# A hybrid decoder layer on 8 cores: other operands for small VectorE instructions, and weights stored earlier as bf16

## The chip, the cores and the metric

One Trainium2 chip, all 8 cores, one launch. Each core takes two of the 16 sequences; no core talks to another. The time is that of the slowest core, in microseconds (us), the median of several executions. The engines are TensorE (PE), VectorE (DVE), ScalarE (ACT), GpSimd (POOL) and SyncE (SP), the last of which only starts transfers here.

## What is computed

One layer of a decoder, cut to what matters here:

```python
h, u = x, rms_norm(x, norm_mix_pre) * (1 + sc1) + sh1      # x is (16, 2048, 1024)
proj = u @ w_in                                            # q, k, v | dq, dk, dv, z, beta, a | gates
# (A) attention, window 128, in blocks of 128 queries x 256 keys, 8 heads
scores = q @ k.T / 8 + bias                                # masked outside the band
m = maximum(max(scores, axis=-1), sink)
p = exp(scores - m); probs = p / (sum(p) + exp(sink - m)); y_attn = probs @ v
# (B) causal depthwise conv of width 4 over dq, dk, dv, silu, then the chunked delta rule
y_dn = gated_deltanet(silu(causal_depthwise_conv(dqkv, dn_conv_w)), ...)
y = (sigmoid(ga) * (y_attn @ wa) + sigmoid(gd) * (y_dn @ wd)) @ w_out
h = h + g1 * rms_norm(y, norm_mix_post)
# FFN: up-projection, causal depthwise conv of width 3, GELU(gate) * value, down-projection
u = rms_norm(h, norm_ffn_pre) * (1 + sc2) + sh2
gate, val = split(causal_depthwise_conv(u @ w_up, ffn_conv_w))
y = (gelu(gate) * val) @ w_down
h = h + g2 * rms_norm(y, norm_ffn_post)
```

## The kernel before

**Tiles and stages.** A core walks over 8 tiles of 512 tokens, four per sequence. A tile goes through the first norm (`xA` to `xT`), the projections with the DeltaNet conv (`q`, `k`, `v`, `cvP`, `z`), attention (`at`) in four blocks `b` of 128 tokens, the delta rule (`dn`), the gates (`ma`, `md`), the output projection (`wo`), the second norm (`pnA` to `pnT`), 22 pairs `pr` of the up-projection (`up`; `two` is 0 for the gate and 1 for the value) and the down-projection (`dw`). The mixer of tile t+1 runs between the steps of the FFN of tile t. Each engine works through a fixed order, a list of steps with times written out in the code (`PLACES_OF`, `HEAD_OF`), which the change doesn't touch; the transfers' places in the orders of SP and POOL follow from it and from `_how`. Only the orders and semaphores tie the engines: `Sig.up(mark)` counts a semaphore up at a named mark, `Sig.at(mark, n)` is what others wait for.

**PSUM banks.** `BANK` gives each step its bank of 512 float32 columns. `take(bank, freed)` on TensorE waits for what the last user of the bank named as freed, and notes what the next must wait for.

**FFN border.** A causal conv needs the last two columns of the tile before. ScalarE writes `acc = w2 * p` over all 512 columns (L1479, for the value L1484) and keeps the last two in `hff`; POOL turns them into the border's share `cff`. VectorE adds the shifted products from PSUM, one column back (L1831) and two columns back (L1833, for the value L1836), and at the end of a pair adds `cff` to columns 0 and 1 of gate and value in one instruction (L1839). POOL adds the value's product of one column back (L2047) and multiplies GELU(gate) by the value (L2039). GELU (L1493) and L2047 wait for L1839 (mark `h`). TensorE takes the banks back after L1833 and L1836.

**Conv halo.** The same with width 4: ScalarE L1339, three products on VectorE (L1641) per group of 128 channels `c`, and for each pair of groups one instruction adds `cdn` to columns 0 to 2 (L1645); SiLU (L1352) waits for it.

**Scores.** For each block there are four score steps of two heads each (TensorE L1028): VectorE adds the bias from PSUM into `sc` (L1676), takes the negated row maximum into `nm` (L1680) and the minimum with the negated sink (L1682); at the fourth, L1687 subtracts `nsink` from `nm` into `es`. ScalarE's exponentials (L1372) wait for L1682. TensorE takes the bank back after L1676.

**Norm after the FFN.** ScalarE leaves the sums of squares of both halves in `p2_ss`; VectorE adds them and a constant (L1809; after the mixer it is L1807, on one operand), POOL takes the power -1/2 (L2026), VectorE scales (L1822, L1823), POOL adds the residual (L2033). L1738 is a small VectorE instruction of the delta rule that reads PSUM and SBUF.

**Weights.** They lie as float32 in HBM (`wts`), cut into 33 units of 0.5 to 1 MB each in bf16. Each use of a unit takes the next of 4 slots `wring`. `_how` says how: "cast", a load by POOL's queue that converts float32 to bf16 (L1865); "keep", the same, after which SP stores the slot into `wsc` (L2095); "load", SP loads the bf16 copy (L2091). A slot is refilled after its unit was used, and after its store has landed. `kept` is the tile in which a unit is stored: tiles before it cast, tiles after it load.

Of the kernel before, what the change touches and what calls it, by code (L numbers as in the profile page):

```python
# [563 lines left out]
def _how(u):  # L564

    t, n = u
    kept = 1 + NAMES.index(n) % 3
    return "cast" if t < kept else "keep" if t == kept else "load"
# [48 lines left out]
def build_program():  # L617
# [24 lines left out]
    with contextlib.ExitStack() as st:  # L642
# [118 lines left out]
        def sig(name, *marks):  # L761
            return Sig(sem(name), list(marks))
# [37 lines left out]
        V_cv = sig("v_cv", "a0", "a1", "a2", "b0", "b1", "b2", "h")  # L800
# [25 lines left out]
        P_up, A_up, V_up = sig("p_up", "g", "v"), sig("a_up", "g", "v"), sig("v_up", "g1", "g0", "v0", "h")  # L826
# [57 lines left out]
        def _(pe):  # L884
# [126 lines left out]
            def at(t, b, i_):  # L1011
# [3 lines left out]
                if i_ < 4:  # L1015
                    n = SC_NO["at", t, b, i_]
                    p = take(bank, V_sc.at("b", n))
# [183 lines left out]
            def up(t, pr, two):  # L1201
# [3 lines left out]
                if two:  # L1205
                    p = take(BANK["up", t, pr, 1], V_up.at("v0", n), A_up.at("v", n))
                else:
                    p = take(BANK["up", t, pr, 0], V_up.at("g0", n), A_up.at("g", n))
# [23 lines left out]
        def _(act):  # L1232
# [96 lines left out]
            def cvP(t, c):  # L1329
# [9 lines left out]
                fn(out=cvp[(c // 2) % 3][:, c % 2, :], in_=p, func=AF.Copy, scale=vc(V_DNC, 36 + c))  # L1339
                fn(out=hdn[:, c, :], in_=p[:, T - 3:T], func=AF.Copy).then_inc(*A_cv.up("c"))  # L1340

            def cvS(t, c):
                w.wait_ge(*V_cv.at("h", t * 6 + c // 2))
# [125 lines left out]
            def up(t, pr, two):  # L1469
# [3 lines left out]
                if two == 0:  # L1473
# [5 lines left out]
                    fn(out=acc[:, 0, :], in_=p, func=AF.Copy, scale=vc(V_FFC, 88 + pr))  # L1479
                    fn(out=hff[:, pr, :], in_=p[:, T - 2:T], func=AF.Copy).then_inc(*A_up.up("g"))  # L1480
                else:
                    ch = NPAIR + pr
                    w.wait_ge(*P_up.at("v", n))
                    fn(out=acc[:, 1, :], in_=p, func=AF.Copy, scale=vc(V_FFC, 88 + ch))  # L1484
# [20 lines left out]
        def _(dve):  # L1505
# [126 lines left out]
            def cvP(t, c):  # L1632
# [4 lines left out]
                for jt in range(3):  # L1637
                    sh = 3 - jt
                    if jt:
                        w.wait_ge(*V_cv.at(f"{ab}{jt - 1}", n // 2))  # L1640
                    stt(out=acc[:, c % 2, sh:T], in0=p[:, 0:T - sh], scalar=vc(V_DNC, jt * 12 + c), in1=acc[:, c % 2, sh:T], op0=ALU.mult, op1=ALU.add).then_inc(*V_cv.up(f"{ab}{jt}"))  # L1641
                if c % 2:
                    w.wait_ge(*V_cv.at("b2", n // 2))
                    w.wait_ge(*G_cd.at("d8", t))
                    tt(out=acc[:, :, 0:3], in0=acc[:, :, 0:3], in1=cdn[:, c - 1:c + 1, :], op=ALU.add).then_inc(*V_cv.up("h"))  # L1645
# [16 lines left out]
            def at(t, b, i_):  # L1662
                g = t * NB + b
                nk = 128 if first_of(t) and b == 0 else 256
                if i_ < 4:
# [10 lines left out]
                    tt(out=sc[i_ % 2][:, :, 0:nk], in0=v3(ps[BANK["at", t, b, i_]], 2, 256)[:, :, 0:nk], in1=bias[:, 2 * i_:2 * i_ + 2, 256 - nk:256],  # L1676
# [513 lines left out]
```

## Time and profile before

| | us |
|---|---|
| median of 3 runs | 2607.89 |
| lowest, highest | 2601.81, 2643.04 |
| the profiled execution | 2595.61 |
| its span, first to last instruction, slowest core (4) | 2594.1 |
| spans of the 8 cores | 2581.2 to 2594.1 |
| busy on core 4: TensorE, VectorE, ScalarE, POOL | 2239.4, 1716.2, 1440.4, 1285.0 |

The profile is of one execution, of its slowest core. The stretches shown below run from the first L1836 of one tile's up-projection to that of the next: each holds the FFN of one tile and the mixer of the next. The mean of an instruction that sometimes has to stand inside its engine contains that time. A wait in the list of waits is idle time of an engine before an instruction, put down to what came last. Times in the views of order are us from the start of the span.

### The profile page before, as it was taken

How to read it: one execution, taken by the hardware profiler on the slowest of the kernel's cores; microseconds unless marked ns; L12 is line 12 of the kernel's file. 1: busy time of each engine (PE TensorE's matmuls, PEld its weight loads, DVE VectorE, ACT ScalarE, POOL GpSimd, SP SyncE). 2: the span in 40 equal slices, each digit the busy share in tenths (PEclk: the TensorE clock that was granted, in tenths of full speed). 3: DMA queues.
4: the chain of work that ended last, by engine and by line, in shares of the span. 5: the costliest groups of instructions: out<-in, count | busy, mean ns of one | idle time of the engine just before them, and what ended most of it. 6: DMA issues, size and time to landing. Idle time of an engine off the chain costs nothing.

```text
span 2594.1 us, 47933 instructions; the slowest of 8 cores (2581.2 to 2594.1 us)
## 1 busy us (share of the span) xinstructions
PE 2239.4 (86%) x14138; PEld 1199.4 (46%) x14138; DVE 1716.2 (66%) x2974; ACT 1440.4 (56%) x3216; POOL 1285.0 (50%) x1262
## 2 busy tenths in 40 slices
PE   2765887898889997999979998999989998998796
PEld 1334534454344544555445554555445554554342
DVE  1564557856587666976698666966688667965372
ACT  1453446744478445764468545764478445763371
POOL 0242236653466535663466625663366525653463
PEclk9777997999989998999989998999989998998898
DMA  9823573578947877475635543334523343233342
GB/s 172 168 53 69 104 133 71 93 141 189 188 82 156 183 184 181 115 159 176 194 108 171 159 157 140 107 119 139 183 84 125 133 163 116 99 118 118 130 155 81
DMA packets 60439, 351.25 MB, mean 135 GB/s; under 512 B 6899, under 2 KB 8092, under 8 KB 33308
## 3 DMA queue, kind: packets, MB, share of 16 engines
q1 hardware_dynamic: 44204, 241.44, 27.0%
q0 software_dynamic: 15984, 106.75, 24.3%
q8 instruction: 123, 2.02, 0.3%
q14 instruction: 128, 1.05, 0.1%
HBM read 406.64 MB, written 48.26 MB: 175 GB/s over the span
## 4 chain that ended last, share of the span: by engine, by line
PE 52%; DVE 21%; issue 12%; DMA 6%; ACT 4%; POOL 2%; DVEq 1%; ACTq 0%; POOLq 0%; SPq 0%
PE ps L963 23%; PE ps L1221 11%; DVE rA L1641 3%; DMA wr<-wts 2%; DVE nm L1680 2%; DVE rA L1676 2%; PE ps L1171 2%; DVE rF L1831 2%; DVE rF L1836 2%; PE ps L945 1%; PE ps L953 1%; DMA rN<-selc 1%; PE ps L1106 1%; DVE rN L1762 1%; PE ps L1120 1%
## 5 line engine op out<-in xcount | busy, mean ns | idle before, releaser
L963 PE MATMUL ps<-uT,wr 128*128 128x512 bf16 x4928 | 1137.2, 381 | 37.0 <-DVE rF L1833 11.5
L963 PEld LDWEIGHTS ps<-uT,wr 128*128 128x128 bf16 x4928 | 467.6, 98 | 570.4 <-issue 74.0
L1221 PE MATMUL ps<-wr,rH 128*128 128x512 bf16 x1408 | 324.1, 379 | 1.1 <-ACT rF L1488 0.6
L2047 POOL TENSOR_TENSOR rF<-rF 128x511 f32<-128x511 f32 x176 | 223.7, 1271 | 173.1 <-DVE rF L1839 146.8
L2039 POOL TENSOR_TENSOR rH<-rF 128x512 bf16<-128x512 f32 x176 | 223.9, 1273 | 103.0 <-ACT rF L1493 92.7
L1641 DVE SCALAR_TENSOR_TENSOR rA<-ps,vec,rA 128x509 f32<-128x509 f32 (+2 forms) x288 | 213.9, 747 | 67.8 <-ACT hdn L1340 47.2
L1221 PEld LDWEIGHTS ps<-wr,rH 128*128 128x128 bf16 x1408 | 133.8, 98 | 140.9 <-issue 2.6
L1762 DVE TENSOR_TENSOR rN<-ps,mk 128x512 bf16<-128x512 f32 x192 | 130.0, 684 | 66.1 <-PE ps L1106 65.6
L2033 POOL TENSOR_TENSOR xh<-xh,rH 128x1024 f32<-128x1024 f32 x64 | 151.6, 2369 | 37.3 <-DVE rH L1819 31.5
L1479 ACT ACTIVATE rF<-ps,vec 128x512 f32<-128x512 f32 x176 | 121.6, 691 | 69.1 <-POOL rH L2039 46.9
L1418 ACT ACTIVATE rN<-ps 128x512 bf16<-128x512 f32 x160 | 93.5, 599 | 111.5 <-PE ps L1116 111.4
L2021 POOL TENSOR_TENSOR rH<-rH 128x512 bf16<-128x512 f32 x64 | 73.7, 1155 | 158.2 <-DVE rH L1798 141.7
L1836 DVE SCALAR_TENSOR_TENSOR rF<-ps,vec,rF 128x510 f32<-128x510 f32 x176 | 130.5, 741 | 27.0 <-ACT rF L1488 26.5
L1484 ACT ACTIVATE rF<-ps,vec 128x512 f32<-128x512 f32 x176 | 121.6, 691 | 44.5 <-PE ps L963 43.5
L1831 DVE SCALAR_TENSOR_TENSOR rF<-ps,vec,rF 128x511 f32<-128x511 f32 x176 | 130.9, 744 | 20.5 <-ACT hff L1480 19.3
L1833 DVE SCALAR_TENSOR_TENSOR rF<-ps,vec,rF 128x510 f32<-128x510 f32 x176 | 131.6, 748 | 18.3
L1372 ACT ACTIVATE rA<-rA,nm 128x256 bf16<-128x256 f32 (+1 forms) x256 | 125.9, 497 | 31.0 <-DVE nm L1682 27.6
L1198 PE MATMUL ps<-wr,rH 128*128 128x512 bf16 x512 | 120.4, 391 | 11.9 <-DMA wr<-wts 4.9
L1488 ACT ACTIVATE rF<-ps,vec 128x511 f32<-128x511 f32 x176 | 123.2, 700 | 2.5 <-POOL rF L2047 2.5
L2011 POOL TENSOR_TENSOR rN<-rN,half 128x4 f32<-128x4 f32 x32 | 32.9, 1027 | 184.6 <-DVE rN L1782 184.6
L1493 ACT ACTIVATE rF<-rF 128x512 f32<-128x512 f32 x176 | 111.0, 637 | 20.8 <-DVE rF L1839 20.5
L1865 POOL DMA_DIRECT2D wr<-wts x99 | 58.8, 594 | 127.1 <-PE ps L1171 49.9
(218 smaller groups left out, 4174.9 us busy)
## 6 DMA issues: line engine op xcount, KB each, us to landing
wr<-wts POOLq DMA_DIRECT2D x65, 1024.0 KB, 11.6
wr<-wsc_up SPq DMA_DIRECT2D x54, 1024.0 KB, 5.3
wr<-wts POOLq DMA_DIRECT2D x31, 768.0 KB, 8.9
wr<-wsc_dn SPq DMA_DIRECT2D x22, 1024.0 KB, 5.2
xnb<-x SPq DMA_DIRECT2D x32, 512.0 KB, 7.9
xh<-x SPq DMA_DIRECT2D x32, 512.0 KB, 6.4
out<-xh SPq DMA_DIRECT2D x32, 512.0 KB, 5.1
wr<-wsc_ma SPq DMA_DIRECT2D x21, 768.0 KB, 4.5
```

Of the source, the lines that this page charges most:

```text
L963: i = mm(out=p, lhsT=wu[:, kc, c0:c0 + 128], rhs=uT[t % 2][:, kc, :], start=kc == 0, stop=kc == KC - 1)
L1221: i = mm(out=p, lhsT=hidT[:, fc, blk(b)], rhs=wd[:, f, :], start=fc == 0, stop=fc == NPAIR - 1)
L1372: i = fn(out=P[:, h, 0:nk], in_=sc[i_ % 2][:, e, 0:nk], func=AF.Exp, bias=nm[g % 2][:, h:h + 1], accum_out=den[g % 2][:, h:h + 1])
L1488: fn(out=fft[pr % 2][:, 1:T], in_=p[:, 0:T - 1], func=AF.Copy, scale=vc(V_FFC, 44 + ch)).then_inc(*A_up.up("v"))
L1641: stt(out=acc[:, c % 2, sh:T], in0=p[:, 0:T - sh], scalar=vc(V_DNC, jt * 12 + c), in1=acc[:, c % 2, sh:T], op0=ALU.mult, op1=ALU.add).then ...
L1762: tt(out=S["Z"], in0=pb(f"y{l}"), in1=mk[:, l, :].unsqueeze(1).to_broadcast([128, 4, 128]), op=ALU.mult).then_inc(*VD.up(f"z{l}"))
L1831: stt(out=acc[:, 0, 1:T], in0=p[:, 0:T - 1], scalar=vc(V_FFC, 44 + pr), in1=acc[:, 0, 1:T], op0=ALU.mult, op1=ALU.add).then_inc(*V_up.up(" ...
L1833: stt(out=acc[:, 0, 2:T], in0=p[:, 0:T - 2], scalar=vc(V_FFC, pr), in1=acc[:, 0, 2:T], op0=ALU.mult, op1=ALU.add).then_inc(*V_up.up("g0"))
L1836: stt(out=acc[:, 1, 2:T], in0=p[:, 0:T - 2], scalar=vc(V_FFC, NPAIR + pr), in1=acc[:, 1, 2:T], op0=ALU.mult, op1=ALU.add).then_inc(*V_up.u ...
L2033: tt(out=xh[:, b, :], in0=xh[:, b, :], in1=yt[n % 2], op=ALU.add).then_inc(*G_po.up("x"))
L2039: tt(out=hidT[:, pr, :], in0=ffp[pr % 3][:, 0, :], in1=ffp[pr % 3][:, 1, :], op=ALU.mult).then_inc(*G_hid.up("h"))
L2047: tt(out=acc, in0=acc, in1=fft[pr % 2][:, 1:T], op=ALU.add).then_inc(*G_up.up("v"))
```

## The change

Four small sums get other operands, and one constant of the plan of transfers changes.

- **FFN border.** ScalarE writes only columns 2 to 511. VectorE computes columns 0 and 1 as `p * w2 + cff`, one instruction for the gate (`gh`) and one for the value (`h`). The gate's product of two columns back comes first, then the border, then the product of one column back. GELU waits for `g1` (the gate's last), the banks come free after `g1` and `h`.
- **Conv halo.** Likewise, per group instead of per pair, after the first of the three products; SiLU of a group waits for that group's last product.
- **Score maximum.** The reduction writes into columns 0 and 1 of the score bank, the minimum reads them from there; the bank comes free after the minimum (`m`) and no longer after the addition of the bias (`b`).
- **Sum of partial squares.** One operand becomes a pointer scalar.
- **`kept`** is 1 or 2 instead of 1, 2 or 3: a unit is cast in tile 0 or in tiles 0 and 1, and stored in tile 1 or 2.

The value's ScalarE copy (L1484) is cut to columns 2 to 511 like the gate's, and POOL's halo step waits for `b2`; these lines are left out.

```diff
@@ _how
-    kept = 1 + NAMES.index(n) % 3
+    kept = 1 + NAMES.index(n) % 2
...
-        V_cv = sig("v_cv", "a0", "a1", "a2", "b0", "b1", "b2", "h")
+        V_cv = sig("v_cv", "a0", "ah", "a1", "a2", "b0", "bh", "b1", "b2")
...
-                    p = take(bank, V_sc.at("b", n))
+                    p = take(bank, V_sc.at("m", n))
...
-                    p = take(BANK["up", t, pr, 1], V_up.at("v0", n), A_up.at("v", n))
+                    p = take(BANK["up", t, pr, 1], V_up.at("h", n), A_up.at("v", n))
...
-                    p = take(BANK["up", t, pr, 0], V_up.at("g0", n), A_up.at("g", n))
+                    p = take(BANK["up", t, pr, 0], V_up.at("g1", n), A_up.at("g", n))
...
-                fn(out=cvp[(c // 2) % 3][:, c % 2, :], in_=p, func=AF.Copy, scale=vc(V_DNC, 36 + c))
+                fn(out=cvp[(c // 2) % 3][:, c % 2, 3:T], in_=p[:, 3:T], func=AF.Copy, scale=vc(V_DNC, 36 + c))
...
-                w.wait_ge(*V_cv.at("h", t * 6 + c // 2))
+                w.wait_ge(*V_cv.at("ab"[c % 2] + "2", t * 6 + c // 2))
...
-                    fn(out=acc[:, 0, :], in_=p, func=AF.Copy, scale=vc(V_FFC, 88 + pr))
+                    fn(out=acc[:, 0, 2:T], in_=p[:, 2:T], func=AF.Copy, scale=vc(V_FFC, 88 + pr))
...
-                w.wait_ge(*V_up.at("h", n))
+                w.wait_ge(*V_up.at("g1", n))
...
                 for jt in range(3):
                     sh = 3 - jt
                     if jt:
-                        w.wait_ge(*V_cv.at(f"{ab}{jt - 1}", n // 2))
+                        w.wait_ge(*V_cv.at(f"{ab}{jt - 1}" if jt > 1 else ab + "h", n // 2))
                     stt(out=acc[:, c % 2, sh:T], in0=p[:, 0:T - sh], scalar=vc(V_DNC, jt * 12 + c), in1=acc[:, c % 2, sh:T], op0=ALU.mult, op1=ALU.add).then_inc(*V_cv.up(f"{ab}{jt}"))
-                if c % 2:
-                    w.wait_ge(*V_cv.at("b2", n // 2))
-                    w.wait_ge(*G_cd.at("d8", t))
-                    tt(out=acc[:, :, 0:3], in0=acc[:, :, 0:3], in1=cdn[:, c - 1:c + 1, :], op=ALU.add).then_inc(*V_cv.up("h"))
+                    if jt == 0:
+                        w.wait_ge(*G_cd.at("d8", t))
+                        stt(out=acc[:, c % 2, 0:3], in0=p[:, 0:3], scalar=vc(V_DNC, 36 + c), in1=cdn[:, c, :], op0=ALU.mult, op1=ALU.add).then_inc(*V_cv.up(ab + "h"))
 
             def cvN(t, c):
                 n8 = t * 8 + c
...
                             w.wait_ge(*A_cs.at("s", t * 12 + 11))
                         if g > 1:
                             w.wait_ge(*A_es.at("e", g - 2))
-                    tt(out=sc[i_ % 2][:, :, 0:nk], in0=v3(ps[BANK["at", t, b, i_]], 2, 256)[:, :, 0:nk], in1=bias[:, 2 * i_:2 * i_ + 2, 256 - nk:256],
+                    p = ps[BANK["at", t, b, i_]]
+                    tt(out=sc[i_ % 2][:, :, 0:nk], in0=v3(p, 2, 256)[:, :, 0:nk], in1=bias[:, 2 * i_:2 * i_ + 2, 256 - nk:256],
                        op=ALU.add).then_inc(*V_sc.up("b"))
                     w.wait_ge(*V_sc.at("b", n))
                     h = slice(2 * i_, 2 * i_ + 2)
-                    dve.tensor_reduce(out=nm[g % 2][:, h], in_=sc[i_ % 2][:, :, 0:nk], axis=AX.X, op=ALU.max, negate=True).then_inc(*V_sc.up("r"))
+                    dve.tensor_reduce(out=p[:, 0:2], in_=sc[i_ % 2][:, :, 0:nk], axis=AX.X, op=ALU.max, negate=True).then_inc(*V_sc.up("r"))
                     w.wait_ge(*V_sc.at("r", n))
-                    tt(out=nm[g % 2][:, h], in0=nm[g % 2][:, h], in1=nsink[:, h], op=ALU.min).then_inc(*V_sc.up("m"))
+                    tt(out=nm[g % 2][:, h], in0=p[:, 0:2], in1=nsink[:, h], op=ALU.min).then_inc(*V_sc.up("m"))
                     if i_ == 3:
                         if g > 1:
                             w.wait_ge(*V_av.at("d", g - 2))
...
                 if kind == "pw":
                     ts(out=r[:, :], in0=pw_ss[:, b:b + 1], scalar1=1.0 / D, scalar2=4 * RMS_EPS, op0=ALU.mult, op1=ALU.add).then_inc(*V_pv.up("v"))
                 else:
-                    stt(out=r[:, :], in0=p2_ss[:, 0, b:b + 1], scalar=D * RMS_EPS, in1=p2_ss[:, 1, b:b + 1], op0=ALU.add, op1=ALU.add).then_inc(*V_pv.up("v"))
+                    ts(out=r[:, :], in0=p2_ss[:, 0, b:b + 1], scalar1=p2_ss[:, 1, b:b + 1], scalar2=D * RMS_EPS, op0=ALU.add, op1=ALU.add).then_inc(*V_pv.up("v"))
 
             def post(kind, t, b):
                 n = PO_NO[kind, t, b]
...
                 acc, p = ffp[pr % 3], ps[BANK["up", t, pr, two]]
                 if two == 0:
                     w.wait_ge(*A_up.at("g", n))
+                    stt(out=acc[:, 0, 2:T], in0=p[:, 0:T - 2], scalar=vc(V_FFC, pr), in1=acc[:, 0, 2:T], op0=ALU.mult, op1=ALU.add).then_inc(*V_up.up("g0"))
+                    w.wait_ge(*G_cf.at("f3", t))
+                    stt(out=acc[:, 0, 0:2], in0=p[:, 0:2], scalar=vc(V_FFC, 88 + pr), in1=cff[:, pr, :], op0=ALU.mult, op1=ALU.add).then_inc(*V_up.up("gh"))
+                    w.wait_ge(*V_up.at("gh", n))
                     stt(out=acc[:, 0, 1:T], in0=p[:, 0:T - 1], scalar=vc(V_FFC, 44 + pr), in1=acc[:, 0, 1:T], op0=ALU.mult, op1=ALU.add).then_inc(*V_up.up("g1"))
-                    w.wait_ge(*V_up.at("g1", n))
-                    stt(out=acc[:, 0, 2:T], in0=p[:, 0:T - 2], scalar=vc(V_FFC, pr), in1=acc[:, 0, 2:T], op0=ALU.mult, op1=ALU.add).then_inc(*V_up.up("g0"))
                 else:
                     w.wait_ge(*A_up.at("v", n))
                     stt(out=acc[:, 1, 2:T], in0=p[:, 0:T - 2], scalar=vc(V_FFC, NPAIR + pr), in1=acc[:, 1, 2:T], op0=ALU.mult, op1=ALU.add).then_inc(*V_up.up("v0"))
-                    w.wait_ge(*V_up.at("v0", n))
                     w.wait_ge(*G_cf.at("f3", t))
-                    tt(out=acc[:, :, 0:2], in0=acc[:, :, 0:2], in1=cff.rearrange("p (two r) k -> p two r k", two=2)[:, :, pr, :], op=ALU.add).then_inc(*V_up.up("h"))
+                    stt(out=acc[:, 1, 0:2], in0=p[:, 0:2], scalar=vc(V_FFC, 88 + NPAIR + pr), in1=cff[:, NPAIR + pr, :], op0=ALU.mult, op1=ALU.add).then_inc(*V_up.up("h"))
 
             def dw(t, b):
                 w.wait_ge(*P_dw.at(f"02{b}", t))
```

## Rows read from the trace of the kernel before

**Rows 1.** The windows view, core 4: start:end, length, busy us by engine, clock, DMA

```profile
435.80:748.70 312.90, 276.32 (x1737) 147.90 (x1735) 210.56 (x368) 179.72 (x399) 170.66 (x174) 0.95 0.70 141
748.70:1050.90 302.20, 273.15 (x1752) 146.21 (x1751) 211.82 (x367) 182.25 (x408) 164.81 (x165) 0.97 0.68 158
1050.90:1341.60 290.70, 267.40 (x1731) 143.73 (x1730) 217.61 (x369) 176.61 (x402) 161.17 (x157) 0.96 0.61 162
```

**Rows 2.** VectorE's instructions by form, costliest first: busy us, mean ns, idle us before

```profile
L1839 DVE TENSOR_TENSOR rF<-rF,cff 128x4 f32<-128x4 f32 x176 | 82.3, 468 | 19.6 <-DVE rF L1836 2.3
L1680 DVE TENSOR_REDUCE nm<-rA 128x2 f32<-128x512 f32 x120 | 82.3, 686 | 13.5 <-DVE rA L1676 1.4
...
L1682 DVE TENSOR_TENSOR nm<-nm,nsink 128x2 f32<-128x2 f32 x128 | 62.1, 485 | 13.4
...
L1822 DVE SCALAR_TENSOR_TENSOR rH<-rF,por,g2w 128x512 f32<-128x512 f32 x32 | 29.8, 932 | 2.5 <-POOL por L2026 2.4
...
L1809 DVE SCALAR_TENSOR_TENSOR por<-p2ss 128x1 f32<-128x1 f32 x32 | 19.6, 613 | 31.6 <-ACT jk L1467 31.5
L1645 DVE TENSOR_TENSOR rA<-rA,cdn 128x6 f32<-128x6 f32 x48 | 18.8, 392 | 5.9 <-DVE rA L1641 1.7
...
L1687 DVE TENSOR_TENSOR es<-nm,nsink 128x8 f32<-128x8 f32 x32 | 9.9, 310 | 3.3
```

**Rows 3.** Single lines: count, ns min/median/max of one, first and last start

```profile
L1839 DVE TENSOR_TENSOR rF<-rF,cff x176: 162/165/2086, 436.7 to 2535.6; 128x4 f32<-128x4 f32 x176
...
L1682 DVE TENSOR_TENSOR nm<-nm,nsink x128: 160/162/2751, 133.6 to 2284.3; 128x2 f32<-128x2 f32 x128
...
L1807 DVE TENSOR_SCALAR por<-pwss x32: 140/154/154, 375.9 to 2443.3; 128x1 f32<-128x1 f32 x32
...
L1738 DVE TENSOR_TENSOR rN<-ps,rN x32: 149/160/164, 163.4 to 2332.8; 128x4 f32<-128x4 f32 x32
...
L1831 DVE SCALAR_TENSOR_TENSOR rF<-ps,vec,rF x176: 731/749/751, 433.9 to 2532.5; 128x511 f32<-128x511 f32 x176
```

**Rows 4.** Order of time, core 4, conv stage: start us, us, engine, line, operands

```profile
1839.14 2.36 POOL L2033 TENSOR_TENSOR xh<-xh,rH 128x1024 f32<-128x1024 f32 x1
...
1839.29 2.23 DVE L1645 TENSOR_TENSOR rA<-rA,cdn 128x6 f32<-128x6 f32 x1
```

**Rows 5.** TensorE's waits, whole span: for whom, us, times, longest

```profile
PE ps L1028 <- DVE rA L1676: 11.7, 7, 3.9
PE ps L963 <- DVE rF L1833: 11.5, 12, 2.4
...
PE ps L1054 <- DVE rA L1676: 10.6, 5, 2.6
```

**Rows 6.** Order of time, VectorE, fourth score of a block

```profile
1609.55 1.58 DVE L1682 TENSOR_TENSOR nm<-nm,nsink 128x2 f32<-128x2 f32 x1
1611.24 0.17 DVE L1687 TENSOR_TENSOR es<-nm,nsink 128x8 f32<-128x8 f32 x1
```

**Rows 7.** Order of time, POOL and VectorE, norm after the FFN

```profile
1480.31 2.35 POOL L2033 TENSOR_TENSOR xh<-xh,rH 128x1024 f32<-128x1024 f32 x1
1480.50 2.18 DVE L1809 SCALAR_TENSOR_TENSOR por<-p2ss 128x1 f32<-128x1 f32 x1
...
1482.67 0.74 DVE L1822 SCALAR_TENSOR_TENSOR rH<-rF,por,g2w 128x512 f32<-128x512 f32 x1
```

**Rows 8.** Order of time, TensorE, at the first scores of a tile

```profile
1612.88 0.59 PE L1054 MATMUL ps<-identb,rA 128*128 128x128 bf16 x4 [2.63 <-DVE rA L1676]
1614.60 0.58 PE L1078 MATMUL ps<-identb,dvT 128*128 128x128 bf16 x4 [1.13 <-DVE rN L1725]
```

**Rows 9.** POOL's casting weight loads in the three stretches of rows 1

```profile
L1865 POOL DMA_DIRECT2D wr<-wts x31: 530/593/639, 444.1 to 714.4; - x31
...
L1865 POOL DMA_DIRECT2D wr<-wts x24: 527/593/639, 762.1 to 1016.4; - x24
...
L1865 POOL DMA_DIRECT2D wr<-wts x13: 593/617/639, 1066.3 to 1290.5; - x13
```

More of the change, by code:

```diff
@@ L825, in build_program @@
         V_pv, V_po, G_pr, G_po = sig("v_pv", "v"), sig("v_po", "y"), sig("g_pr", "r"), sig("g_po", "x")
-        P_up, A_up, V_up = sig("p_up", "g", "v"), sig("a_up", "g", "v"), sig("v_up", "g1", "g0", "v0", "h")
+        P_up, A_up, V_up = sig("p_up", "g", "v"), sig("a_up", "g", "v"), sig("v_up", "g0", "gh", "g1", "v0", "h")
         A_ge, G_up, G_hid = sig("a_ge", "g"), sig("g_up", "v"), sig("g_hid", "h")
@@ L1483, in up @@
                     w.wait_ge(*P_up.at("v", n))
-                    fn(out=acc[:, 1, :], in_=p, func=AF.Copy, scale=vc(V_FFC, 88 + ch))
+                    fn(out=acc[:, 1, 2:T], in_=p[:, 2:T], func=AF.Copy, scale=vc(V_FFC, 88 + ch))
                     fn(out=hff[:, ch, :], in_=p[:, T - 2:T], func=AF.Copy)
@@ L1897, in cd @@
                 if t:
-                    w.wait_ge(*V_cv.at("h", t * 6 - 1))
+                    w.wait_ge(*V_cv.at("b2", t * 6 - 1))
                 else:
```

## The prediction

> **What bounds the kernel now.** I read the times of the cores first, then the busy time by stretch, then the forms of VectorE's instructions, then who waits for whom, and last the order of time in four short places. TensorE sets the pace: in a steady tile (the stretch from 1050.9) it is busy 267 of 290.7 us [rows 1]. VectorE is next, 218 us there, ScalarE has 177. So nothing freed on VectorE counts unless TensorE stood waiting for it; the 23 us that TensorE leaves idle in a steady tile are the most that can be won there. The two stretches before it are longer, 312.9 and 302.2 us [rows 1].
>
> The reader is to see one more thing, in the mean against the median. The four instructions that the change replaces work on 1 to 6 columns and cost 392 to 613 ns in the mean [rows 2], but the median of L1839 is 165 and of L1682 162 ns, with maxima of 2086 and 2751 [rows 3]. A small instruction that sometimes takes 2 us is standing, not working. What holds it is in the order of time: POOL's L2033 runs from 1839.14 for 2.36 us, and L1645, begun at 1839.29, ends with it [rows 4]. All four read two operands from SBUF while POOL reads SBUF. L1807 (one operand) never exceeded 154 ns, L1738 (PSUM and SBUF) never 164 [rows 3].
>
> **The change, part by part.**
>
> *Stalls removed.* Mean less median, times the count [rows 2, 3]: L1839 176 x (468 - 165) = 53.3 us; L1682 128 x (485 - 162) = 41.3; L1645, priced as L1839, 48 x (392 - 165) = 10.9; L1809, priced as L1807's 154, 32 x (613 - 154) = 14.7. The sum is 120 us of VectorE, 15 a tile.
>
> *Work added.* FFN border: 352 instructions for 176; conv halo: 96 for 48. Each reads PSUM columns and one SBUF operand, as L1738 does, so 0.16 us (never under 0.149 nor over 0.164 [rows 3]): 224 more x 0.16 = 36 us. VectorE is busy 120 - 36 = 84 us less.
>
> *FFN.* Stalls of 53 us go, 176 x 0.16 = 28 us come: 25 net. Behind the border on VectorE come the products of the next pair (L1831), which read PSUM and do not stand (751 ns at most [rows 3]), so this time is truly freed. But POOL, whose work held the port, is also the border's consumer, and could not have started sooner. GELU now waits for the gate only; ScalarE has room for it [rows 1]. TensorE waited for the gate's bank 12 times, 11.5 us in all [rows 5]; otherwise the up-projection runs at TensorE's own pace. I let a quarter of the 25 count: 6 us won, bounds 0 and 25.
>
> *Conv.* A stall of 2.23 us [rows 4] has ScalarE's SiLU behind it. Of the 10.9 us, the 48 additional instructions take back 7.7; but the stalls lie together on the path and the added ones are spread. I take 5 us won, from -8 (the added ones on the path, the stalls off it) to 11.
>
> *Score maximum.* The maximum is written to columns 0 and 1 of the score bank. No row shows VectorE writing PSUM; nearest are L1680 into SBUF at 686 ns [rows 2], and L1738, which reads PSUM for the price of SBUF [rows 3]. I take no difference; at worst 0.1 us on 128, 13 us of VectorE. L1682 then costs 0.16. Part of its stall goes nowhere: after the fourth score of a block L1687 follows at once, also with two SBUF operands. At 1609.55 L1682 stood 1.58 us and L1687 then took 0.17 [rows 6]; with L1682 let through, L1687 stands until the same moment. One score in four is such, and with long stalls; of 41 us I count 26 as freed, and 10 of these as won, for the stage where TensorE waits for VectorE. Bounds 0 and 26.
>
> *Sum of partial squares.* L1809 stood 2.18 us beside L2033; L1822 after it took 0.74 [rows 7], reads y2s and g2w, both SBUF, and will stand there instead. Its consumer is POOL, which was busy. I take 0; at best 14.7 us. The Trainium skill (SBUF — State Buffer, Who interferes with whom) says that a scalar operation on one SBUF tensor can enter a mode that takes the port shared with GpSimd; by that the new one-column form could stand as before. L1807, of that kind, was never over 154 ns [rows 3]. The sum is the same by both, since the stall is inherited.
>
> *The bank is held longer.* This is the price. TensorE may take a score bank only after L1682, no longer after L1676: 0.69 + 0.16 us and two hand-overs of about 0.10 (from the end of L1682 at 1611.13 to 1611.24 is one [rows 6]), 1.05 us later. TensorE waited 7 times at L1028 and 5 at L1054 for just that release [rows 5]: 12 x 1.05 = 12.6 us. Releases that are now just in time come on top: were a third of the 128 scores such, 45 us; all, 134. TensorE runs in order, so what is behind waits too. Against that, the 2.63 us wait at 1612.88 is followed by one of 1.13 for another instruction at 1614.60 [rows 8], which would swallow such a delay. I take 18 us, half swallowed: 9 us lost, bounds 0 and 45. The gate's bank comes free one small instruction later, 12 waits x 0.2 = 2 us [rows 5], the conv's and the value's banks about 1: 3 us lost.
>
> *Loads.* The edit of `kept` is no VectorE edit. Of 33 weight units, 17 (not 11) are stored in tile 1, 16 (not 11) in tile 2, none (not 11) in tile 3. POOL's casting loads fall from 99 to 82, SP's loads rise from 165 to 182, the stores stay 33. The stretches of 312.9, 302.2 and 290.7 us had 31, 24 and 13 such loads [rows 1, 9]: 11.5 us for the 11 loads from 13 to 24, 1.0 each, and 1.5 each from 24 to 31. By the code's order the second stretch's 24 become 20 and the first's 31 become 30: 4 x 1.0 + 1.5 = 5.5 us won. Against that, 11 stores move forward into tiles 1 and 2; a slot is refilled only after its store has landed, and on SP a store that waits for its unit holds the loads and the outputs queued behind it. No row prices that. I take 5 us won, from -3 to 8.
>
> **Sum.** Won: 6 + 5 + 10 + 0 + 5 = 26 us. Lost: 9 + 3 = 12. Net 14 us. The profiled execution took 2595.6 us (its span 2594.1, 1.5 around it), 12.3 under the median of 2607.9; so 2582 on its scale, 2594 against the median.
>
> The Trainium skill (VectorE: DVE Perf Modes, The TRN2 errata) speaks against the change: its table gives an operation from PSUM 62 cycles more than one from SBUF, an estimate of 65 ns on each of 576 small instructions, 37 us of VectorE; with a quarter on the path the net would be 5 us instead of 14. The trace has L1738 from PSUM at a median of 160 ns and L1839 from SBUF at 165 [rows 3]; the sum goes by the rows.
>
> **Rivals.**
> - *The bank decides (slower).* The later release meets a third of the scores and nothing swallows it: 45 lost instead of 9, so 22 us slower, 2630. For it: TensorE in order, 12 waits already there. Against: VectorE is earlier by the stalls it lost, and its releases with it. It turns the sign once 23 us of delay reach the end; 2% slower needs 75, over half of the 134. Chance 0.17, of which 0.05 beyond 2%.
> - *All freed time counts.* VectorE's 84 us less the 30 that are inherited (15 by L1687, 15 by L1822) are 54, with 5 from the loads and no bank loss 59 us: 2549. For it: at 1612.88 and 1614.60 TensorE's waits end on VectorE [rows 8]. Against: TensorE is busy 92% of a steady tile. Chance 0.08.
> - *The port is not freed.* If a pointer scalar counts as a second SBUF operand, the new forms stand too: the stalls stay, 36 us are added, a quarter on the path, and with the banks' 12 and the loads' 5 it is 16 us slower, 2624. Against: L1831 has just this form, and 176 of it lie between 731 and 751 ns [rows 3]. Chance 0.03.
> - *Hidden anyway.* Gains and losses cancel within 5 us: 2603 to 2613. Chance 0.22.
> - *The forecast's case:* 5 to 45 us faster, 2563 to 2603. Chance 0.50.
>
> The granted clock, 0.95 to 0.97 in these stretches [rows 1], moves each of them: 0.01 of a 291 us tile is up to 3 us. It follows how the waits fall; I give it no sign.
>
> **Range and chances.** 2562 to 2620 holds the forecast's case, the cancelling one and half of the bank's, 0.80. Within 2% (2555.7 to 2660.1), about what a measurement of this kernel can tell from no change, 0.88; faster 0.07, slower 0.05.
>
> **What would show it.** New border, halo and minimum at 0.16 us, mean like median; L1687 and L1822 with higher means than their 310 and 932 ns [rows 2]; TensorE's waits at L1028 and L1054 now for the minimum, and longer than 22 us in all; the second stretch some 4 us nearer to the third; VectorE busy 84 - 30 = 54 us less than now. I am wrong if the small instructions that read PSUM stand as well, if steady tiles get longer than 291 us, or if they fall under 285.

## The result, and the profile after

The changed kernel is about 1% faster: ratio 0.9898 to the kernel before, 95% interval 0.9862 to 0.9933, so 26.6 us (17 to 36) of 2607. Its profiled execution took 2576.17 us, against 2595.6 before. (The median of all its runs stands above that, since two of the four ran with one die at a lower clock; the ratio leaves those out.) That is inside the range, and about twice the gain that was forecast (14). It lies within 2% of before, to which the prediction gave 0.88.

VectorE's forms in the changed kernel: form, count, then busy us in all, mean ns of one, idle us just before them.

```profile
L1680 DVE TENSOR_REDUCE ps<-rA 128x2 f32<-128x512 f32 x120 | 83.4, 695 | 13.5 <-DVE rA L1676 1.4
...
L1840 DVE SCALAR_TENSOR_TENSOR rF<-ps,vec,cff 128x2 f32<-128x2 f32 x176 | 36.9, 210 | 0.0
L1833 DVE SCALAR_TENSOR_TENSOR rF<-ps,vec,cff 128x2 f32<-128x2 f32 x176 | 36.8, 209 | 0.0
L1822 DVE SCALAR_TENSOR_TENSOR rH<-rF,por,g2w 128x512 f32<-128x512 f32 x32 | 36.0, 1124 | 5.8 <-POOL por L2027 5.0 <-issue 0.4
...
L1682 DVE TENSOR_TENSOR nm<-ps,nsink 128x2 f32<-128x2 f32 x128 | 20.4, 160 | 13.7 <-DVE ps L1680 0.5
L1644 DVE SCALAR_TENSOR_TENSOR rA<-ps,vec,cdn 128x3 f32<-128x3 f32 x96 | 20.3, 211 | 0.0
L1687 DVE TENSOR_TENSOR es<-nm,nsink 128x8 f32<-128x8 f32 x32 | 18.5, 579 | 3.3
...
L1809 DVE TENSOR_SCALAR por<-p2ss 128x1 f32<-128x1 f32 x32 | 6.7, 209 | 32.9 <-ACT jk L1467 32.8
```

Against [rows 2] the reader is to see three things. The four means of 392 to 613 ns are gone. L1687 and L1822, which still read two operands from SBUF, rise from 310 to 579 and from 932 to 1124 ns. And the border and halo forms, with a pointer scalar, cost 210 ns and not the 160 of the forecast, though the idle time before them is zero where L1839 had 19.6 us.

Single lines of the changed kernel: ns min/median/max of one, first and last start.

```profile
L1833 DVE SCALAR_TENSOR_TENSOR rF<-ps,vec,cff x176: 203/209/216, 435.1 to 2515.3; 128x2 f32<-128x2 f32 x176
...
L1682 DVE TENSOR_TENSOR nm<-ps,nsink x128: 158/160/161, 130.5 to 2264.3; 128x2 f32<-128x2 f32 x128
...
L1809 DVE TENSOR_SCALAR por<-p2ss x32: 195/214/215, 575.4 to 2558.5; 128x1 f32<-128x1 f32 x32
...
L1687 DVE TENSOR_TENSOR es<-nm,nsink x32: 166/395/1825, 136.6 to 2264.6; 128x8 f32<-128x8 f32 x32
...
L1822 DVE SCALAR_TENSOR_TENSOR rH<-rF,por,g2w x32: 739/752/2689, 577.7 to 2560.8; 128x512 f32<-128x512 f32 x32
```

None of the new forms ever stood: the longest L1833 took 216 ns, where L1839 went up to 2086 [rows 3].

The stretches of [rows 1] after, on the slowest core (3), in the windows view:

```profile
436.40:753.30 316.90, 277.61 (x1735) 148.05 (x1734) 203.05 (x395) 179.30 (x399) 169.78 (x173) 0.95 0.70 149
753.30:1049.00 295.70, 271.45 (x1752) 145.90 (x1750) 201.93 (x396) 181.32 (x408) 161.56 (x162) 0.97 0.68 169
1049.00:1335.80 286.80, 267.68 (x1730) 144.40 (x1728) 200.85 (x397) 175.71 (x401) 156.56 (x150) 0.96 0.51 158
```

In the steady stretch VectorE is busy 201 us for 218, TensorE 267.7 for 267.4, and the tile is 3.9 us shorter. What was won is idle time of TensorE: over the whole span it is 2594.1 - 2239.4 = 354.7 us before and 2574.6 - 2240.5 = 334.1 after.

TensorE's waits in the changed kernel: for whom, us in all, times, longest.

```profile
PE ps L1028 <- DVE nm L1682: 17.0, 9, 4.1
...
PE ps L1054 <- DVE nm L1682: 8.2, 6, 1.7
...
PE ps L1120 <- DVE nm L1682: 6.5, 5, 1.5
...
PE ps L1082 <- DVE nm L1682: 5.1, 7, 1.7
PE ps L963 <- DVE rF L1835: 5.1, 10, 1.5
...
PE ps L1073 <- DVE nm L1682: 3.3, 5, 1.4
```

The held bank is there: TensorE now waits for the minimum, at L1028 and L1054 as in [rows 5] and at other lines too, while its waits for the gate's products at L963 fell from 11.5 to 5.1 us. A wait that [rows 5] leave out and the forecast does not price fell as well, in the delta rule (L1116, for the product of L1762). Before, and in the changed kernel:

```profile
PE ps L1116 <- DVE rN L1762: 12.7, 23, 0.9
```

```profile
PE ps L1116 <- DVE rN L1762: 6.2, 10, 1.2
```

Mean over the eight cores of the stretches between the first value products of two tiles (us), worked out from the starts of those products; "head" is all before the first. Each row is one profiled execution:

| kernel | head | 1 | 2 | 3 | 4 | 5 | 6 | 7 | rest |
|---|---|---|---|---|---|---|---|---|---|
| before | 432.5 | 313.4 | 300.9 | 290.5 | 291.8 | 291.4 | 289.0 | 247.0 | 132.4 |
| changed | 431.3 | 313.2 | 297.8 | 285.6 | 287.6 | 289.3 | 284.7 | 246.1 | 130.7 |
| all but `kept` | 432.6 | 309.7 | 297.8 | 284.4 | 287.9 | 289.4 | 284.9 | 245.7 | 132.1 |
| FFN alone | 433.8 | 311.9 | 300.6 | 287.8 | 288.4 | 289.1 | 287.2 | 245.9 | 132.3 |
| `kept` alone | 432.9 | 315.4 | 303.3 | 291.0 | 292.4 | 291.0 | 289.0 | 247.4 | 131.0 |
| all stored in tile 1 | 439.8 | 316.3 | 305.1 | 290.0 | 292.7 | 291.4 | 290.0 | 247.9 | 131.6 |
| sum of squares alone | 436.3 | 312.7 | 303.4 | 290.6 | 291.1 | 292.1 | 288.7 | 246.9 | 132.2 |

The changed kernel wins 2 to 5 us in each of stretches 3 to 6, 3 in stretch 2 and little before it. The last row, of an edit that gained nothing (experiment 8), is a gauge: from stretch 3 on it is within 0.7 us of before, but its head and stretch 2 are 3.8 and 2.5 us longer, so differences of that size there tell nothing.

### The profile page after: what moved, and what is told of

It is laid out like the page before. It is cut to its first block, busy times and chain, and to the rows that moved or that the text cites. A ratio compares the mean times of both kernels' runs of the same rounds, so it can differ in the third digit from the quotient of the medians.

```text
span 2574.6 us, 47980 instructions; the slowest of 8 cores (2556.9 to 2574.6 us)
## 1 busy us (share of the span) xinstructions
PE 2240.5 (87%) x14138; PEld 1204.6 (47%) x14138; DVE 1637.5 (64%) x3198; ACT 1436.8 (56%) x3216; POOL 1270.6 (49%) x1245
## 3 DMA queue, kind: packets, MB, share of 16 engines
q0 software_dynamic: 13536, 90.49, 21.1%
## 4 chain that ended last, share of the span: by engine, by line
PE 66%; DVE 12%; issue 8%; DMA 6%; ACT 4%; POOL 2%; DVEq 1%; POOLq 0%; ACTq 0%; SPq 0%
PE ps L963 32%; PE ps L1221 11%; DMA wr<-wts 3%; PE ps L1198 2%; PE ps L1171 2%; PE ps L1008 2%; DVE ps L1680 2%; PE ps L1185 2%; DVE rA L1676 2%; PE ps L1106 2%; PE ps L945 1%; PE ps L1120 1%; PE ps L953 1%; PE ps L1116 1%; PE ps L1082 1%
## 5 line engine op out<-in xcount | busy, mean ns | idle before, releaser
L963 PE MATMUL ps<-uT,wr 128*128 128x512 bf16 x4928 | 1138.7, 382 | 27.4 <-DVE rA L1641 6.2
L963 PEld LDWEIGHTS ps<-uT,wr 128*128 128x128 bf16 x4928 | 469.5, 98 | 559.1 <-issue 60.7
L1762 DVE TENSOR_TENSOR rN<-ps,mk 128x512 bf16<-128x512 f32 x192 | 130.1, 685 | 76.7 <-PE ps L1106 76.1
L1479 ACT ACTIVATE rF<-ps,vec 128x510 f32<-128x510 f32 x176 | 121.9, 693 | 73.3 <-POOL rH L2040 43.0
L1831 DVE SCALAR_TENSOR_TENSOR rF<-ps,vec,rF 128x510 f32<-128x510 f32 x176 | 131.0, 744 | 44.0 <-ACT hff L1480 43.2
L1838 DVE SCALAR_TENSOR_TENSOR rF<-ps,vec,rF 128x510 f32<-128x510 f32 x176 | 130.8, 743 | 37.4 <-ACT rF L1488 37.1
L1484 ACT ACTIVATE rF<-ps,vec 128x510 f32<-128x510 f32 x176 | 121.8, 692 | 42.6 <-PE ps L963 41.5
L1198 PE MATMUL ps<-wr,rH 128*128 128x512 bf16 x512 | 124.9, 401 | 12.1 <-POOL rH L2022 3.3
L1339 ACT ACTIVATE rA<-ps,vec 128x509 f32<-128x509 f32 x96 | 66.0, 688 | 106.2 <-PE ps L963 106.1
L2027 POOL TENSOR_TENSOR por<-por,half 128x1 f32<-128x1 f32 x64 | 39.0, 610 | 148.0 <-DVE por L1809 84.2
```

The lines of the kernel that those rows point to most:

```text
L963: i = mm(out=p, lhsT=wu[:, kc, c0:c0 + 128], rhs=uT[t % 2][:, kc, :], start=kc == 0, stop=kc == KC - 1)
L1198: i = mm(out=p[:, 512 * hf:512 * hf + 512], lhsT=m1[:, kc, blk(b)], rhs=wo_[:, kc, :], start=kc == 0, stop=kc == KC - 1)
L1762: tt(out=S["Z"], in0=pb(f"y{l}"), in1=mk[:, l, :].unsqueeze(1).to_broadcast([128, 4, 128]), op=ALU.mult).then_inc(*VD.up(f"z{l}"))
L1831: stt(out=acc[:, 0, 2:T], in0=p[:, 0:T - 2], scalar=vc(V_FFC, pr), in1=acc[:, 0, 2:T], op0=ALU.mult, op1=ALU.add).then_inc(*V_up.up("g0"))
L1838: stt(out=acc[:, 1, 2:T], in0=p[:, 0:T - 2], scalar=vc(V_FFC, NPAIR + pr), in1=acc[:, 1, 2:T], op0=ALU.mult, op1=ALU.add).then_inc(*V_up.u ...
```

## The experiments

Twelve kernels, each timed in five rounds against the kernel before on the same chip. Results are ratios with 95% intervals; the us are of 2605. Where a kernel has another part of the change alone, its diff is that part of the diff above.

**1. Only `kept`** (`% 3` to `% 2`).

> The kernel before with the edit of kept alone (units stored in tile 1 or 2; 82 casting loads on POOL's queue instead of 99). Theory (fewer casting loads help only where they are dense): the second stretch (FFN of tile 1, mixer of tile 2) gets 3 to 4 us shorter, the first 0 to 1.5, the steady stretches from tile 3 on nothing; in all 3 to 5 us of 2595, a ratio near 0.998. Rival A (the stores moved forward block slots and SP's queue): the first two stretches get longer, ratio over 1.001. Rival B (the loads carry most of the 1% gained): ratio near 0.992, steady stretches shorter too.

Measured 1.0012 [1.0002, 1.0022]: 3 us slower (1 to 6). The casting loads did fall as counted: the stretches of [rows 9] have 30, 20 and 6 in the changed kernel. But stretch 2 is not shorter (303.3 for 300.9 us, a difference that the table can't tell from none). The 5 us won are not there. The ratio is that of rival A (over 1.001), whose cause, blocked slots and a blocked queue, is not shown.

**2. All but `kept`.**

> The changed kernel with kept as before (99 casting loads). Theory: the steady stretches are as short as with the whole change (285 to 289 us against 290 to 292), the second stretch is 3 to 4 us longer than with it; 17 to 20 us faster than before, ratio near 0.993. Rival (the loads carry most): ratio near 0.998 and steady stretches as before.

Measured 0.9918 [0.9885, 0.9950]: 21 us faster (13 to 30). At least most of the gain is VectorE's. Its interval overlaps that of the whole change, so whether `kept` gives or takes beside the other edits isn't told. The second stretch was to be 3 to 4 us longer than in the changed kernel; it is 297.8 us in both.

**3. The hold alone**, stalls left in.

```diff
-                    p = take(bank, V_sc.at("b", n))
+                    p = take(bank, V_sc.at("m", n))
```

> The kernel before, with one wait moved: TensorE takes a score bank back after the minimum L1682 and not after L1676; maximum and minimum stay in SBUF with their stalls, so the hold is 1.05 us plus the stall longer. It prices the hold by itself. Theory (half of it swallowed by later waits): 5 to 15 us slower, ratio 1.002 to 1.006, 1 to 2 us in each steady stretch. Rival A (nothing swallowed): 30 us and more slower, ratio over 1.011. Rival B (all swallowed): ratio within 0.001 of 1.

Measured 1.0088 [1.0069, 1.0106]: 23 us slower (18 to 28), more than expected. TensorE's waits in it:

```profile
PE ps L1028 <- DVE nm L1682: 22.7, 9, 4.3
...
PE ps L1082 <- DVE nm L1682: 13.4, 7, 2.5
...
PE ps L1106 <- DVE nm L1682: 11.7, 6, 2.5
...
PE ps L1120 <- DVE nm L1682: 7.3, 5, 1.6
```

I added such rows (TensorE waiting for the bias addition or the minimum, at whatever line of its own) for each core. The mean of eight is 73.3 us, and 27.9 before: 45 more us of waits for 23 of time. In time, half of the added waiting is swallowed, as the forecast had it; what it had too low is the waits. (How the 23 us are made up is told behind experiment 12.)

**4. The score part alone** (maximum into PSUM, bank held).

> The kernel before with the score part alone: maximum to PSUM, minimum from PSUM, bank held to the minimum. Theory (about 10 us won by the stalls that are freed, about 9 lost by the hold): within 0.002 of 1; L1682 at 0.16 us in mean and maximum, L1687's mean up from 0.31 to 0.55 us or more by the stall it inherits. Rival A (the freed stalls are worth more than the hold): ratio 0.997 or less, 1.5 us off each steady stretch. Rival B (the hold costs more): 1.003 or more.

Measured 0.9959 [0.9936, 0.9982]: 11 us faster (5 to 17) where no gain beyond 0.2% was expected, although TensorE waits 50.4 us for the score chain.

**5. The FFN part alone.**

> The kernel before with the FFN border alone changed (two small instructions from PSUM for one from SBUF, gate and value apart). Forecast theory: 6 us faster (0 to 25), since the freed 53 us of stalls on VectorE count a quarter. Rival A (freed stalls are worth more than taken, as the score part alone showed with 10 us net of a held bank): 12 to 20 us faster, tiles 3 to 6 shorter by 2 to 3 us each. Rival B (the border's consumer waited for the same port holder, nothing was won): within 2 us of before. In each case the 352 border instructions cost about 0.21 us, mean like median, and VectorE is busy about 53 + 28 - 74 = some 8 us less net.

Measured 0.9949 [0.9934, 0.9964]: 13 us faster (9 to 17), twice the 6 of the forecast. Stretches 3 to 6 are 1.8 to 3.4 us shorter (table). By the groups' busy time little was saved, 82.3 us gone and these two come:

```profile
L1840 DVE SCALAR_TENSOR_TENSOR rF<-ps,vec,cff 128x2 f32<-128x2 f32 x176 | 36.8, 209 | 0.0
L1833 DVE SCALAR_TENSOR_TENSOR rF<-ps,vec,cff 128x2 f32<-128x2 f32 x176 | 36.7, 208 | 0.0
```

Yet the page's VectorE total, which counts overlapping time once, falls by 36.4 us (1716.2 to 1679.8). The order of time tells why. Before (start us, us):

```profile
1099.37 0.75 DVE L1836 SCALAR_TENSOR_TENSOR rF<-ps,vec,rF 128x510 f32<-128x510 f32 x1 [1.00 <-ACT rF L1488]
1100.22 0.16 DVE L1839 TENSOR_TENSOR rF<-rF,cff 128x4 f32<-128x4 f32 x1
```

and in the changed kernel:

```profile
1103.42 0.74 DVE L1838 SCALAR_TENSOR_TENSOR rF<-ps,vec,rF 128x510 f32<-128x510 f32 x1
1104.08 0.21 DVE L1840 SCALAR_TENSOR_TENSOR rF<-ps,vec,cff 128x2 f32<-128x2 f32 x1
1104.21 0.75 DVE L1831 SCALAR_TENSOR_TENSOR rF<-ps,vec,rF 128x510 f32<-128x510 f32 x1
1104.87 0.21 DVE L1833 SCALAR_TENSOR_TENSOR rF<-ps,vec,cff 128x2 f32<-128x2 f32 x1
1105.19 0.75 DVE L1835 SCALAR_TENSOR_TENSOR rF<-ps,vec,rF 128x511 f32<-128x511 f32 x1
```

L1839 waited for L1836's result and began 0.10 us after its end (median 104 ns of 176). L1840 waits for nothing of VectorE's own and begins 0.08 us before L1838 ends (median 83 ns of 176). So an independent small instruction occupies 0.21 - 0.08 = 0.13 us, and the removed wait was 0.10 us of its own. Per pair 0.10 + 0.468 = 0.57 us went and 2 x 0.126 = 0.25 came: 0.32 x 176 = 57 us freed, in place of the forecast's 25. The page agrees: 36.4 us of busy time and the 19.6 of idle before L1839.

Where the freed time reaches TensorE is not where the forecast looked. It named the waits for the gate's products, 11.5 us [rows 5]; with the FFN part alone these are still 8.9. The larger fall is in the delta rule, whose instructions share VectorE with the border, at the wait that was 12.7 us before:

```profile
PE ps L1116 <- DVE rN L1762: 6.0, 9, 1.0
```

It falls by 6.6 to 7.0 us on each of the eight cores, of some 12 (mean of the eight) that TensorE's idle time falls by.

The Trainium skill (VectorE: DVE Perf Modes, The DRAIN you can't avoid) says that the next operation doesn't start until the pipe is empty, that one which isn't held starts earlier, and that a semaphore between two operations costs nothing extra. The trace agrees with the earlier start (83 ns ahead of the end without a wait) and differs on the semaphore (104 ns behind the end with one).

**6. The same, GELU late as before.**

```diff
-                w.wait_ge(*V_up.at("g1", n))
+                w.wait_ge(*V_up.at("h", n))
```

> The FFN border as in the change, but GELU still waits for the border of the value, as before. The FFN part alone gave 13 us. Theory 1 (the removed stalls are what counts, since TensorE waits for VectorE's products): still 10 to 13 us faster than before. Theory 2 (the gain is that GELU starts earlier, after the gate alone): only 0 to 5 us faster.

Measured 0.9945 [0.9914, 0.9976]: 14 us faster (6 to 22), not less than the part with the early GELU. Theory 1 holds, theory 2 (at most 5 us) falls; what GELU's earlier start is worth is too small for these intervals.

**7. The conv part alone.**

> The kernel before with the conv halo alone changed. Forecast theory: 5 us faster (from -8 to 11). Rival A (the added instructions and the halo in the middle of the chain of products eat it): 0 to 4 us slower. Rival B (nothing of the conv stage is on the path): within 2 us. The 96 halo instructions cost 0.21 us each, so VectorE is busy within 2 us of what it was.

Measured 0.9988 [0.9978, 0.9999]: 3 us faster (0 to 6). VectorE is busy 8 us less, where 2 at most was expected: these instructions overlap too.

**8. The sum of partial squares alone.**

> The kernel before with only the sum of partial squares changed to a pointer scalar. Forecast theory: 0 us, within 3 either way: L1809 falls from 0.61 to 0.21 us (12.8 us over 32), and L1822 behind it, with two operands from SBUF, rises by most of that (0.93 to about 1.3 us). Rival (the stall is really freed): 5 to 13 us faster and L1822 unchanged.

Measured 1.0010 [0.9993, 1.0027]: no gain (2 faster to 7 slower). Its two lines:

```profile
L1822 DVE SCALAR_TENSOR_TENSOR rH<-rF,por,g2w 128x512 f32<-128x512 f32 x32 | 35.7, 1115 | 4.3 <-POOL por L2026 3.6 <-issue 0.4
...
L1809 DVE TENSOR_SCALAR por<-p2ss 128x1 f32<-128x1 f32 x32 | 6.7, 209 | 32.6 <-ACT jk L1467 32.5
```

L1809 lost 12.9 us and L1822 took 5.9 of them; VectorE is busy 6 us less, and that reaches the end nowhere.

**9. Another minimum**: maximum in SBUF, bank released early, pointer scalars.

```diff
-                    tt(out=nm[g % 2][:, h], in0=nm[g % 2][:, h], in1=nsink[:, h], op=ALU.min).then_inc(*V_sc.up("m"))
+                    for e in range(2):
+                        c1 = slice(2 * i_ + e, 2 * i_ + e + 1)
+                        i = ts(out=nm[g % 2][:, c1], in0=nm[g % 2][:, c1], scalar1=nsink[:, c1], scalar2=None, op0=ALU.min)
+                    i.then_inc(*V_sc.up("m"))
```

> The kernel before with only the score minimum changed, another way than in the changed kernel: the maximum stays in SBUF, the minimum is two one-column instructions with a pointer scalar, and the score bank comes free after the bias addition as before. Nothing is left out. Forecast theory: the hold was what the score part gave back, so this is faster than before by the score part's 10 us plus the hold's 9 to 23 us, 19 to 33 us in all. Rival A (the stalls lengthen the hold; once they are gone the hold costs little): 10 to 15 us faster, like the score part alone. Rival B (a pointer scalar from SBUF beside an operand from SBUF stands at the port as well): means of the two over 0.3 us, no gain or a loss.

Measured 0.9953 [0.9938, 0.9968]: 12 us faster (8 to 16). A scalar from SBUF beside an operand from SBUF does not stand, so rival B falls:

```profile
L1684 DVE TENSOR_SCALAR nm<-nm,nsink x256: 202/212/216, 133.1 to 2274.7; 128x1 f32<-128x1 f32 x128
```

But no 19 us either. The waits for the score chain are 25.5 us for the 50.4 of experiment 4, while VectorE is busy 20.2 us less than before instead of 29.7.

**10. The same, with the bank held.** The edit of experiment 3 on top.

> The minimum as two one-column instructions (as in the run before it, 12 us faster than before) and, on top, the score bank released only after the minimum. It prices the hold where nothing stalls. Forecast theory (the later release costs by its length, 23 us for 1.37 us a score with the stalls in it): the hold is now 0.69 + 0.42 + 0.1 = 1.2 us, so about 20 us slower than without it, 8 us slower than before. Rival (the hold hurts mainly where a stall of up to 2.7 us stretches it): at most 5 us slower than without it, 7 to 12 us faster than before.

Measured 1.0008 [0.9982, 1.0033], against 0.9953 without the hold: 14 us lost, 2 us slower than before (5 faster to 9 slower). By the two intervals the loss is 7 to 22 us. So the hold costs where nothing stalls too, and the rival (at most 5 us) falls. The waits rise from 25.5 to 55.8: 30 us of waits for 14 of time, again about half.

**11. All units stored in tile 1** (`kept = 1` on the kernel before).

> The kernel before with all 33 weight units stored in tile 1: 66 casting loads for 99, all stores in one tile. It doubles and more what the change of kept does. Forecast theory (each casting load saved in the second and third stretch is worth 1.0 us): 10 to 20 us faster, the stretch after the second product shorter. Rival (the stores moved forward cost more than the casts saved, as the change's own part showed with +3 us): 5 to 15 us slower, and the first stretch longer by several us.

Measured 1.0019 [0.9991, 1.0047]: 5 us slower (2 faster to 12 slower). The 10 to 20 us of the forecast's price per load are excluded; that it is slower is not certain. The head is 7.3 us longer and stretches 1 and 2 by 2.9 and 4.2 (table), and TensorE's waits for weights, on its slowest core,

```profile
PE ps L1185 <- DMA wr<-wts: 11.0, 2, 6.9
...
PE ps L1198 <- DMA wr<-wts: 10.0, 2, 6.5
...
PE ps L1221 <- DMA wr<-wts: 3.9, 2, 3.0
...
PE ps L1008 <- DMA wr<-wts: 2.0, 1, 2.0
```

are in the mean of eight cores 21.1 us, against 12.7 before. For `kept` alone they are 12.1, so its 3 us are not waits for weights.

**12. A version meant to beat both**: FFN, conv and sum of squares as in the change, `kept` as before, the minimum of experiment 9.

> A version meant to beat both: FFN, conv and sum of squares as in the change, kept as before, and the minimum as two one-column instructions without holding the bank. If the hold still costs where nothing stalls: 28 to 45 us faster than before, faster than the change's 26 and than the change without kept (21). Rival (the 33 us of VectorE that two instructions of 0.21 us add over one of 0.16 cost what the early release gives): 20 to 28 us faster, no different from the change.

Measured 0.9882 [0.9841, 0.9923]: 31 us faster (20 to 41); its profiled span is 2574.3 us beside the changed kernel's 2574.6. The middle is 4 us better than the whole change and 9 better than experiment 2, its twin with the held bank; the intervals overlap, so it is not shown to beat either, and the rival's 20 to 28 us are not excluded. The waits for the score chain are 23.4 us for 46.5 in the changed kernel, and VectorE is busy 9.4 us more (1646.9 for 1637.5). Both sides of the exchange are there; their difference is small.

**TensorE's idle time and clock in these runs.** Idle is the span less TensorE's busy time, on the slowest core of each profile; the clock is the mean granted share over all cores, in the runs behind each ratio, of the kernel and of the kernel before timed beside it.

| kernel | span | busy | idle | clock | clock before |
|---|---|---|---|---|---|
| before | 2594.1 | 2239.4 | 354.7 | | |
| 3, hold alone | 2624.7 | 2256.9 | 367.8 | 0.933 | 0.936 |
| 9, other minimum | 2586.4 | 2244.0 | 342.4 | 0.937 | 0.937 |
| 10, the same with the hold | 2606.8 | 2255.5 | 351.3 | 0.932 | 0.935 |
| 11, all stored in tile 1 | 2613.2 | 2257.1 | 356.1 | 0.932 | 0.935 |

Experiments 7 and 8 hardly change the time, and their profiles have 2248.1 and 2243.0 us busy and 352.1 and 358.4 idle, so 9 us of busy and 4 of idle time are scatter. Beyond that, the 45 us of waits that the hold adds in experiment 3 raise the idle time by only 13, the 30 of experiment 10 raise it by 9 over experiment 9, and experiment 11 is not more idle at all. The rest of what these three lose is TensorE busy longer at a lower granted clock (0.003 lower in each). The forecast gave the clock no sign; here it takes part of the loss each time. Whether the later releases and the earlier stores bring the clock down, and how, is not shown.

## Why the prediction was right and where it was not

| term (us won) | forecast | measured alone |
|---|---|---|
| FFN | 6 | 13 (9 to 17) |
| conv | 5 | 3 (0 to 6) |
| score maximum with the held bank | 10 - 9 = 1 | 11 (5 to 17) |
| sum of partial squares | 0 | 0 (-7 to 2) |
| loads | 5 | -3 (-6 to -1) |
| gate's, conv's and value's banks | -3 | in the rows above |
| sum | 14 | 24; the whole change 27 (17 to 36) |

The measured parts sum to 13 + 3 + 11 - 3 = 24 (21 with the middle of the sum of squares, -3). So the parts add within their intervals (some 9 us either way for the sum and for the whole). The terms missed both ways: the score part by +10, the FFN by +7, the loads by -8. The range, 12 us slower to 46 faster, was wide enough for each of them; that the middle is no further off than 13 us is in part their cancelling.

*Stalls at the port: right.* Each new form's longest is within 20 ns of its shortest, and the lines with two SBUF operands still stand. "The port is not freed" (2624) is dead. *Inheritance: right in kind, too large in size.* L1687 took 18.5 - 9.9 = 8.6 us and L1822 6.2, where the forecast had 15 and 15. In the order of time L1822 comes one or more VectorE instructions behind L1809 in 27 of 32 cases, so that less of POOL's instruction may be left; that is read, not tried.

*FFN: the failed step is the size of what was freed.* The forecast priced two border instructions at 0.16 us each and no handover, 25 us net; in place of them the traces show 57. Two errors of opposite sign lie in that size: a pointer scalar costs 0.05 us more than priced, and an instruction that waits for nothing hides 0.08 us of itself behind the one before and saves the 0.10 of a wait. The row of L1738 could not tell this, but the order of time before could have: each border began 0.10 us after a product had ended. The share of a quarter agrees, 57 / 4 = 14 for the measured 13 (9 to 17), but not by the path that was given: more than half of what TensorE's idle time lost lies at the delta rule's L1116, some 2 us at the gate's products. That the quarter fits is partly luck.

*Score maximum: the share that counts was too low.* The hold was sized about right. The waits grew from 27.9 to 46.5, 19 us for the forecast's 18, and in experiments 3 and 10 the time grew by half of the waits; of that, though, only 13 of 31 us and 9 of 20 in the profiles are idle time, the rest is busy time at a lower clock, which the forecast's "half swallowed" did not have. Against the same kernel without the hold (experiment 12) it is 23 us of waits, so 9 to 12 lost. What was mis-sized is the gain. Experiment 4 netted 11 with 22.5 us of extra waits (11 lost, an estimate by that half), so the removed stalls gave about 22 of the 30 us that VectorE's page total fell by, where the forecast took 10 of 26. Experiment 9 says the same: 12 won of 20 freed. By these middles 0.6 to 0.7 of the time freed in the score stage counts (by the interval of experiment 9, 0.4 to 0.8), in the FFN about 0.25 (0.16 to 0.30), and the forecast had 0.4 and 0.25.

*Loads: wrong sign.* The counts of casting loads in the first two stretches came out as forecast, their worth didn't; the seven loads fewer in the third (13 to 6) the forecast left without a price. The 1.0 us per load was read from stretches that differ in more than their loads. Experiment 11 leaves 13 and none of the 24 and 13 casting loads in stretches 2 and 3, 24 fewer where the change has 11 fewer, and was not faster. What in the earlier stores costs is open: with all units in tile 1 TensorE waits longer for weights in the head (four cores' mean up to 435 us: 9.8 us for 2.9 before), yet over the whole span it is not more idle, it is busy longer at a lower clock (table behind experiment 12). For the change's own mapping the clock is 0.9353 for 0.9362, too little to tell.

*The rivals.* "All freed time counts" (2549) was too fast, "the bank decides" names a real loss at four to five times its size (45 for 9 to 12). The reduction into PSUM costs 695 ns for 686 [rows 2], within the "at worst 0.1".

*What was to show it.* The waits at L1028 and L1054 are 17.0 + 8.2 = 25.2 us, above 22, though most of the growth is at other lines. VectorE's total fell by 78.7 us, not 54; by the groups' busy times it is 44, since the new instructions' overlap is counted in those. Steady tiles lie between 285 and 291 us but for the sixth stretch, 284.7 (means of the cores), which is just under the 285 that was named as a sign of being wrong. The second stretch did not come nearer to the third: 10.4 us above it before, 12.2 after.

The Trainium skill (SBUF — State Buffer, Who interferes with whom) has the same contention as an exclusive lock on the pair of ports shared by VectorE and GpSimd, and says that an operation on one SBUF tensor can take it in a faster mode. The trace agrees for two SBUF tensors (L1687, median 395 ns, up to 1825); for the one-column forms here it shows no stall, 216 ns at most over 256 of L1684 in experiment 9.

## What to carry to other kernels

Read the maximum beside the median of small instructions. Here a mean a few hundred ns above a low median was standing, and an operand moved out of SBUF, or turned into a pointer scalar, ended it; look then for the next instruction that inherits the stall. Price a small instruction by the gap before it as well as by its duration: one that waits for its own engine's last result cost its whole time and the handover, one that doesn't 0.13 of its 0.21 us. Look for what freed time is worth among all waits for that engine, not only those of the stage in which it is freed. Don't take a list of longer waits for time lost: of 45 us of them only 13 were idle time that was not there before, and the rest of the loss was busy time at a lower clock, so compare idle time, busy time and granted clock over the whole span.

## What was not expected of the hardware

- Two VectorE instructions without a wait between them overlap in the records: the second starts 83 ns (median of 176) before the first ends. With a wait on the first's result it starts 104 ns after.
- A pointer scalar costs some 50 ns on a small instruction: L1809 209 ns in the mean where L1807, of immediates, has at most 154 [rows 3]; border and halo 209 to 211 where L1809 before, the same operation with an immediate, has a median of 160, and L1682, with PSUM and SBUF operands but no scalar, has 160.
- A pointer scalar in SBUF beside one operand in SBUF did not stand at the port in 256 instructions (216 ns at most), nor did one beside PSUM and SBUF operands in 448 (216 ns at most).
- With weights stored earlier, or a bank held longer, TensorE's mean granted clock was 0.003 lower (0.932 for 0.935 in experiments 10 and 11) and its busy time for the same instructions 16 to 18 us longer than before, twice the scatter between profiles. The runs do not show why.
